# A fused two-block network on one core: TensorE without the constant products in front of its waits

## The chip, the cores and the metric

One core of a Trainium2 chip runs the whole program in one launch. The metric is device time in microseconds, the median of several runs; all inputs are packed on the host beforehand, and the weights (some 520 MB) are read from the chip's memory during the run.

## The reference, cut to what matters

Two residual blocks follow each other on 256 tokens of width 1024, in fp32, with a context of 256 more tokens. The constants that the change is about occur nowhere in it.

```python
def first_block(x, c, ctx, ...):                 # one layer
    mod = silu(c) @ w_ada + b_ada                # conditioning: 6 vectors of 1024, likewise for c_ctx
    hc = rmsnorm(ctx, norm1_w) * (1 + mod_c[1]) + mod_c[0]
    ctx_states = context_states(hc, w_in, ...)
    h = rmsnorm(x, norm1_w) * (1 + mod[1]) + mod[0]
    x = x + mod[2] * token_mixer(h, w_in, ..., w_out, ctx_states)       # gated linear attention, retention
    h2 = rmsnorm(x, norm2_w) * (1 + mod[4]) + mod[3]
    x = x + mod[5] * expert_choice_ffn(h2, w_router, w_gate, w_up, w_down)   # 16 experts, 32 tokens each
    return rmsnorm(x, final_norm_w)

def second_block(x, c, ctx, ...):                # two layers l = 0, 1
    hc, hx = modulate(rms_norm(h_ctx)), modulate(rms_norm(x))
    zc, zx = hc @ w_in[l], hx @ w_in[l]          # ten parts of width 256
    x = x + mod_x[2] * (concat(conv, diff_attention, spatial_gating, short_conv) @ w_out[l])
    x = x + mod_x[5] * (square(relu(modulate(rms_norm(x)) @ w1[l])) @ w2[l])
    # layer 0 does the same for the context
    return rms_norm(x, final_g)
```

## The kernel before, in words

Every engine has its own program, written out by hand, and they meet in semaphores. TensorE executes its instructions strictly in the order in which its program issues them. There is no planner: what stands behind a `wait_ge` waits too.

Features lie on the 128 partitions, so a tensor of 1024 features has eight tiles (`KT`). `mm` (line 888) issues every product, which is why nearly all rows of TensorE carry L889. Weights that matter for the precision are split by ScalarE (`w_hi`) and VectorE (`w_lo`) into two rounded parts, and so are the activations (`h_hi`, `h_lo`); `split_product` multiplies them in three products. The other products are plain fp32, and each leaves two matmul records in the trace.

The stages in order of time, on TensorE:

- The start. `norm_sums` adds squares over features by a product with a matrix of ones; `ada_rows` multiplies the conditioning vector with a 2 MB chunk of its weights; ScalarE copies that sum out (line 1778); `ada_columns` turns it into columns by products with only two columns each. Then the first projection begins: for each of eight tiles k it waits for `h_split`, the normed and modulated tile.
- The first mixer, to about 291 us, and its output projection (`project_half`).
- The second norm and the router, 291 to 322 us. `norm_sums(1, T)` (line 1274) sums, ScalarE takes the root (line 1783), VectorE the reciprocal (line 2298), VectorE and ScalarE make `h` (lines 2274 and 1790), and the router's eight products read it. The queue of weight transfers (SyncE's) holds back two expert tiles until TensorE's last conditioning products of this stage, and all further ones until TensorE has used up the tile that lies in their place.
- The 16 experts (`expert_step`), with the context's first layer (`ctx_step`) between their tiles, to about 1066 us.
- Layer 0 and layer 1 of the second block (loop over `layer`, line 1519): norm, projection, attention over eight units (`scores`, transposes, `weigh_values`), output projection (`pair_product(20, ...)`, which waits for `h_split`), and the wide feed-forward part.

`keep_busy(n, bank)` (line 963) issues n fp32 products of `ones` with `ident`, both constants, into a bank of PSUM whose contents nobody reads before they are overwritten. They wait for nothing and signal nothing. It stands at eight places of TensorE's program, two of which are passed in both layers: ten groups, 73 products. Each group stands directly before an instruction that waits.

| group | products | first record at, us | line | what the next instruction waits for |
|---|---|---|---|---|
| start 1 | 6 | 27.39 | 993 | ScalarE's copy of the conditioning sums |
| start 2 | 2 | 29.64 | 995 | transfer of the next conditioning chunk |
| start 3 | 2 | 38.73 | 1011 | ScalarE's copy |
| before the norm sums | 6 | 290.82 | 1273 | squares by VectorE and ScalarE |
| before the router | 14 | 293.02 | 1275 | `h` by VectorE and ScalarE |
| attention, layer 0 | 10 | 1153.69 | 1662 | exponentials by ScalarE |
| output projection, layer 0 | 8 | 1197.24 | 1701 | `h_split` by VectorE |
| start of layer 1 | 14 | 1415.47 | 1536 | `h_split` by VectorE |
| attention, layer 1 | 3 | 1494.66 | 1662 | exponentials by ScalarE |
| output projection, layer 1 | 8 | 1539.15 | 1701 | `h_split` by VectorE |

Of the kernel before, what the change touches and what calls it, by code (L numbers as in the profile page):

```python
# [24 lines left out]
P = 128  # L25
# [101 lines left out]
def build(nc, ap, out):  # L127
    with ExitStack() as ctx:
        TOTAL = 53003
        big = ctx.enter_context(nc.sbuf_tensor("big", [P, TOTAL], F32))  # L130
        PB = [ctx.enter_context(nc.psum_tensor(f"bank{i}", [P, 512], F32))[:, :] for i in range(8)]
# [3 lines left out]
        def S(name):  # L135
            if name not in sems:
                sems[name] = ctx.enter_context(nc.semaphore(name))
            return sems[name]
# [43 lines left out]
        def c0(name, *dims):  # L182
            return view(PERS + names2["c0"][0] + C0_AT[name][0], *dims)
# [18 lines left out]
        ident, ones, sel2 = c0("ident", P), c0("ones", P), c0("sel2", 4, 2)  # L202
# [678 lines left out]
        def _(pe):  # L881
# [6 lines left out]
            def mm(o, l, r, start=True, stop=True):  # L888
                return nc.tensor.matmul(o, l, r, start=start, stop=stop)  # L889
# [7 lines left out]
            def ada_rows(i):  # L897

                l_, _, b, c = ADA[i]
                if b.startswith("slot"):  # L900
                    s = int(b[4])
                    pe.wait_ge(S(f"slot_full{s}"), 16 * (used[s] + 1))
                    used[s] += 1
                else:
                    own_full[OWN_SEM[b]] += 1
                    pe.wait_ge(S("full_" + OWN_SEM[b]), 16 * own_full[OWN_SEM[b]])
                first, last = BATCHES[ada_batch(i)]
                if i == first and ada_last(i, ada_bank):
                    pe.wait_ge(S("ada_part"), ada_batch(ada_last(i, ada_bank) - 1) + 1)
                for kk in range(2):  # L910
                    for g in range(4):
                        k = 2 * g + kk
                        m = mm(PB[c][32 * g:32 * g + 32, :], csil_at(min(l_, 1), k, i - first), ada_buffer(b)[:, k, :],
                               i == first and kk == 0, i == last - 1 and kk == 1)
                m.then_inc(S("ada_ps"), 1)
                if i == last - 1:
                    ada_open.append(ada_batch(i))

            def ada_columns():

                while ada_open:
                    b = ada_open.pop(0)
                    first, last = BATCHES[b]
                    n = last - first
                    l_, j, _, _ = ADA[first]
                    cols = PB[3 if l_ else 7][:, 8 * j:8 * (j + n)].rearrange("p (n x) -> p n x", x=8)
                    if first in (4, 12):
                        pe.wait_ge(S("mod_out"), 4 + first // 12)
                    pe.wait_ge(S("ada_part"), b + 1)
                    for q in range(4):  # L930
                        m = mm(cols[:, :, 2 * q:2 * q + 2], part[:, b % 3, q * P:(q + 1) * P], sel2[:, 0:n, :])
                    m.then_inc(S("ada_cols"), 1)

            def ada_step(*chunks):

                ada_columns()
                for i in chunks:
                    ada_rows(i)

            def norm_sums(k, n):  # L940

                sq = sq_out if ROLLED.get(k) == "out" else h
                if k == 0:
                    order = range(KT)
                else:
                    order = [0, 1, 2, 3, 7, 4] if k == 3 else [0, 7]
                for x, t in enumerate(order):
                    if k == 0:
                        pe.wait_ge(S("sq_a"), min(t + 1, 4))
                        if t >= 4:  # L950
                            pe.wait_ge(S("sq_d"), t - 3)
                    elif k == 3:
                        pe.wait_ge(S("sq_a"), SQ_AT[3] + (2 * t + 2 if t < 4 else 12))
                        if t >= 4:
                            pe.wait_ge(S("sq_d"), SQ_D_AT[3] + (4 if t == 7 else 6))
                    elif t == 0:
                        pe.wait_ge(S("sq_d"), SQ_D_AT[k] + 6)
                    else:
                        pe.wait_ge(S("sq_a"), SQ_AT[k] + KT)
                    m = mm(PB[SS_BANK[k]][:, 0:n], ones, sq[:, t, 0:n], x == 0, x == len(order) - 1)  # L960
                m.then_inc(S("ss"), 1)

            def keep_busy(n, bank):

                for _ in range(n):
                    mm(PB[bank][:, 0:P], ones, ident)

            def bank_free(n):
                if n >= 4:
                    s, v = tiles.emptied(n - 4)  # L970
                    pe.wait_ge(s, v)
# [10 lines left out]
            def split_product(o, st, mv, first, last):  # L982

                mm(o, st[0], mv[0], first, False)
                mm(o, st[1], mv[0], False, False)
                return mm(o, st[0], mv[1], False, last)
# [3 lines left out]
            norm_sums(0, N2)  # L990
            for i in range(2):
                ada_step(i)
            keep_busy(6, 6)
            ada_columns()
            keep_busy(2, 6)
            ada_rows(2)

            def first_parts(p, k):
                return tuple(unit1(v, 2 * p + k // 4)[:, k % 4, :] for v in (w1_hi, w1_lo))
# [4 lines left out]
            for k in range(KT):  # L1004
                if k % 4 == 0:
                    pe.wait_ge(S("w_lo_ready"), k // 4 + 1 + LEAD)
                if k == 2:
                    ada_columns()
                if k == 4:
                    ada_rows(3)  # L1010
                    keep_busy(2, 6)
                    ada_columns()
                pe.wait_ge(S("h_split"), k + 1)
                w = first_parts(0, k)
                for x, (_, N, _, col, _, _, _) in enumerate(first):
                    m = split_product(PB[x][:, 0:N], tuple(v[:, col:col + P] for v in w),
                                      (hh1[k][:, 0:N], h_lo[k][:, 0:N]), k == 0, k == KT - 1)
                    if k == KT - 1:
                        m.then_inc(S("tile_in"), 1)
# [250 lines left out]
            used[W_OUT1_SLOT[1]] += 1  # L1270
            ada_columns()

            keep_busy(6, 1)
            norm_sums(1, T)
            keep_busy(14, 1)
            pe.wait_ge(S("tile_out_D"), tiles.owner.count("D"))
            for k in range(KT):
                pe.wait_ge(S("h_a"), k + 1)
# [251 lines left out]
            for layer in range(2):  # L1530
# [1 line left out]
                k0 = 3 + 2 * layer  # L1532
                norm_sums(k0, N2 if layer == 0 else T)

                if layer:
                    keep_busy(14, 5)

                def layer_norm_sums(r):

# [43 lines left out]
                def pair_product(j, ts, k, h_before, first, last):  # L1583

                    pe.wait_ge(S("h_split"), h_before + 1)
                    for x, t in enumerate(ts):
                        m = split_product(PB[t % 4][:, 0:nf], w_parts(j + x, k), (h_hi[k][:, 0:nf], h_lo[k][:, 0:nf]),
                                          first, last)
                        if last:
                            m.then_inc(S("tile_in"), 1)  # L1590
# [12 lines left out]
                def ada_cols(b):  # L1603

                    pe.wait_ge(S("ada2_part"), b + 1)
                    cols = PB[7][:, 256 + 16 * b:272 + 16 * b].rearrange("p (n x) -> p n x", x=4)
                    for q in range(2):
                        m = mm(cols[:, :, 2 * q:2 * q + 2], part2[:, q * P:(q + 1) * P], sel2)
                    m.then_inc(S("ada2_cols"), 1)
# [49 lines left out]
                scores(1)  # L1659
                for n in ADA2_GAP[layer][1:]:  # L1660
                    ada_step(n)
                keep_busy((10, 3)[layer], 6)
                for u, (s_, qt, hh) in enumerate(units):
                    if u + 2 < len(units):
                        scores(u + 2)
# [32 lines left out]
                for x in range(2, KT):  # L1698
                    if x == 4:
                        ada_cols(ADA2_LAST[layer])  # L1700
                        keep_busy(8, 5)
                    pair_product(20, ts, MIX_ORDER[x], hb + x, False, x == KT - 1)
                for q in range(2, KT):
                    unit_product(20 + q, nf, False, "D")
# [60 lines left out]
        def _(act):  # L1765
# [19 lines left out]
            def norm_shift(k):  # L1785
                a = NORMS[k][0]
                layer, _, row = NORM_SETS[a]
                for t in range(KT):
                    act.wait_ge(S("hn"), t + 1)
                    A(h[:, t, 0:T], h[:, t, 0:T], ACT.Identity, bias=modv[:, layer, row - 8 + t, 0:1]).then_inc(S("h_a"), 1)  # L1790
# [1414 lines left out]
```

## Time and profile before

| | |
|---|---|
| median of 3 runs | 1756.53 us (1756.2 to 1758.65) |
| the profiled execution | 1760.56 us |
| its span, first to last instruction | 1758.7 us |
| TensorE busy with matmuls | 1649.6 us (94%) |
| VectorE, ScalarE busy | 885.0 us (50%), 547.9 us (31%) |
| mean granted clock of TensorE | 0.982 of full speed |
| read from memory | 523.81 MB, 298 GB/s over the span |

All times of single instructions come from the one profiled execution, whose own time is some 4 us above the median of the runs. PE is TensorE's matmuls, PEld its weight loads, DVE is VectorE, ACT ScalarE. A matmul record overlaps the next one, so its own duration (about 280 ns at 2.4 GHz for 256 columns of a split product) is longer than the distance from start to start (about 120 ns). PEclk in a table of stretches is the clock that was granted to TensorE: 1.00 is 2.4 GHz, 0.50 is 1.2 GHz, and values between are a mean over the stretch.

### The profile page before, as it was taken

The numbers are of one execution on the slowest core, as the hardware profiler recorded it, in microseconds if no ns is written. First come the engines' busy times: TensorE is split into PE (matmuls) and PEld (weight loads), VectorE is DVE, ScalarE is ACT, GpSimd is POOL, SyncE is SP. The second block draws the span as 40 slices with busy tenths as digits, with TensorE's granted clock in tenths as the row PEclk, the third lists the DMA queues.
The fourth block names the chain that finished last, engine by engine and source line by source line (L and its number), as shares of the span: only waits on it lengthen the run. The fifth ranks groups of instructions, "written<-read, shape, count | busy, mean of one in ns | idle before, by whom it ended". The sixth has DMA issues, their size and how long they took to land.

```text
span 1758.7 us, 30282 instructions
## 1 busy us (share of the span) xinstructions
PE 1649.6 (94%) x12940; PEld 1254.9 (71%) x12940; DVE 885.0 (50%) x1718; ACT 547.9 (31%) x945; POOL 59.1 (3%) x112
## 2 busy tenths in 40 slices
PE   6999999999999898988999997999999999999997
PEld 3789776555555455555555554968999988699997
DVE  4414554324652211211122125996888787787776
ACT  3224422311410100000000004456555544564443
POOL 0000001100000000000000000000000000000000
PEclk9999999999999999999999997999999999999999
DMA  9853768899999999999999998463455352745430
GB/s 388 360 226 120 279 248 337 365 424 424 424 425 425 425 425 423 425 426 423 426 424 424 425 425 368 168 236 149 148 188 191 143 193 89 293 165 187 176 143 24
DMA packets 65589, 526.57 MB, mean 299 GB/s; under 512 B 6459, under 2 KB 15931, under 8 KB 28353
## 3 DMA queue, kind: packets, MB, share of 16 engines
q1 hardware_dynamic: 51312, 471.18, 66.0%
q0 software_dynamic: 14160, 53.70, 7.6%
q8 instruction: 90, 1.47, 0.3%
q14 instruction: 27, 0.21, 0.0%
HBM read 523.81 MB, written 1.05 MB: 298 GB/s over the span
## 4 chain that ended last, share of the span: by engine, by line
PE 63%; DMA 27%; DVE 7%; ACT 1%; issue 1%; SPq 0%; DVEq 0%
PE bank L889 63%; DMA big<-in_w_exp_down 10%; DMA big<-in_w_exp_gate 7%; DMA big<-in_w_exp_up 6%; DMA big<-in_w_ada 1%; DVE big L2861 1%; DMA big<-in_ada_half 1%; DVE w_lo L2260 1%; DVE big L2260 1%; DMA big<-in_ada_w 1%; DVE big L2918 1%; DVE big L2298 0%; DVE big L2993 0%; DVE big L2603 0%; DVE big L2977 0%
## 5 line engine op out<-in xcount | busy, mean ns | idle before, releaser
L889 PE MATMUL bank<-big 128*32 128x352 f32 (+10 forms) x7368 | 963.2, 417 | 89.6 <-DMA big<-in_w_exp_down 32.8
L889 PEld LDWEIGHTS bank<-big 128*32 128x32 f32 (+4 forms) x7368 | 577.3, 142 | 456.4 <-issue 281.7
L2260 DVE TENSOR_TENSOR w_lo<-big,w_hi 128x1024 fp32r<-128x1024 f32 x212 | 257.7, 1223 | 128.8 <-ACT w_hi L2220 53.1
L889 PE MATMUL bank<-h_lo,w_hi 128*128 128x256 f32 (+1 forms) x1040 | 297.2, 286 | 0.0
L889 PE MATMUL bank<-h_hi,w_hi 128*128 128x256 f32 (+1 forms) x896 | 257.0, 287 | 6.6 <-DVE h_lo L2291 3.7
L889 PE MATMUL bank<-h_hi,w_lo 128*128 128x256 f32 (+1 forms) x896 | 255.0, 285 | 0.0
L889 PEld LDWEIGHTS bank<-h_lo,w_hi 128*128 128x128 f32 x1040 | 199.5, 192 | 0.7
L2260 DVE TENSOR_TENSOR big<-big 128x256 f32<-128x256 f32 (+6 forms) x219 | 112.9, 523 | 152.7 <-ACT big L2055 130.3
L889 PEld LDWEIGHTS bank<-h_hi,w_hi 128*128 128x128 f32 x896 | 171.5, 191 | 10.7 <-DVE h_lo L2260 5.0
L2220 ACT ACTIVATE w_hi<-big 128x1024 fp32r<-128x1024 f32 x120 | 126.9, 1058 | 146.8 <-PE bank L889 146.8
L889 PEld LDWEIGHTS bank<-h_hi,w_lo 128*128 128x128 f32 x896 | 171.7, 192 | 0.7
L889 PE MATMUL bank<-raw_hi,w_hi 128*128 128x258 f32 x512 | 145.9, 285 | 0.0
L889 PE MATMUL bank<-raw_lo,w_hi 128*128 128x258 f32 x512 | 145.6, 284 | 0.0
L889 PE MATMUL bank<-raw_hi,w_lo 128*128 128x258 f32 x512 | 144.6, 282 | 0.0
L2603 DVE SCALAR_TENSOR_TENSOR big<-bank,big 128x256 f32<-128x256 f32 x128 | 53.1, 478 | 137.2 <-PE bank L889 137.2
L2754 DVE SCALAR_TENSOR_TENSOR big<-bank,big 128x256 f32<-128x256 f32 x72 | 31.9, 480 | 138.4 <-PE bank L889 138.4
L889 PEld LDWEIGHTS bank<-raw_hi,w_lo 128*128 128x128 f32 x512 | 97.9, 191 | 0.1
L889 PEld LDWEIGHTS bank<-raw_hi,w_hi 128*128 128x128 f32 x512 | 97.3, 190 | 0.1
L889 PEld LDWEIGHTS bank<-raw_lo,w_hi 128*128 128x128 f32 x512 | 97.0, 189 | 0.0
L2079 ACT ACTIVATE w_hi<-big 128x1024 fp32r<-128x1024 f32 x64 | 67.2, 1054 | 36.5 <-PE bank L889 36.5
L3012 DVE SCALAR_TENSOR_TENSOR big<-bank,big 128x256 f32<-128x256 f32 x144 | 67.5, 480 | 18.1 <-PE bank L889 18.1
L889 PE MATMUL bank<-w_hi,h_lo 128*128 128x256 f32 x272 | 76.2, 280 | 0.0
(263 smaller groups left out, 1363.0 us busy)
## 6 DMA issues: line engine op xcount, KB each, us to landing
big<-in_w_exp_gate SPq DMA_DIRECT2D x64, 1408.0 KB, 22.0
big<-in_w_exp_up SPq DMA_DIRECT2D x64, 1408.0 KB, 21.5
big<-in_w_exp_down SPq DMA_DIRECT2D x48, 1536.0 KB, 22.3
big<-in_mlp_w SPq DMA_DIRECT2D x32, 2048.0 KB, 7.8
big<-in_w_in SPq DMA_DIRECT2D x17, 2048.0 KB, 11.2
big<-in_u_w POOLq DMA_DIRECT2D x64, 512.0 KB, 9.2
big<-in_w_ada SPq DMA_DIRECT2D x12, 2048.0 KB, 13.1
big<-in_ada_w SPq DMA_DIRECT2D x12, 2048.0 KB, 9.4
```

The source lines that it names most:

```text
L889: return nc.tensor.matmul(o, l, r, start=start, stop=stop)
L2079: A(proj_split(w_hi, j), proj_unit(layer, j) if j < 28 else w_unit(j - 28), ACT.Copy) \
L2220: A(round_split(w_hi, m), w_unit(m), ACT.Copy).then_inc(S("w_hi_ready"), 1)
L2260: return V.tensor_tensor(o, a, b, op)
L2603: i_ = V.scalar_tensor_tensor(resid[:, t, 0:T], PB[5 + t // 2 % 2][:, (t % 2) * T:(t % 2 + 1) * T], modv[:, 0, 40 + t, 0:1], resid[:, t, 0 ...
L2754: return V.scalar_tensor_tensor(c_x[:, dt, :], src, modv[:, 1, row + dt, 1:2], c_x[:, dt, :], ALU.mult, ALU.add)
L2861: i_ = V.scalar_tensor_tensor(acc[:, m, :], win, sc, acc[:, m, :], ALU.mult, ALU.add)
L2918: i_ = V.reduce_max(s4[:, c_:c_ + 1], PB[2 * (u % 2) + comp], AX.X, negate=True)
L3012: return V.scalar_tensor_tensor(resid[:, dt, 0:T], bank[:, 0:T], modv[:, 1 + layer, row + dt, 0:1], resid[:, dt, 0:T], ALU.mult, ALU.add)
```

## The change

The helper and all its calls go. Nothing is put in their place, and no wait or signal is changed.

```diff
@@ -960,11 +960,6 @@
-            def keep_busy(n, bank):
-
-                for _ in range(n):
-                    mm(PB[bank][:, 0:P], ones, ident)
-
@@ -990,9 +985,7 @@
             norm_sums(0, N2)
             for i in range(2):
                 ada_step(i)
-            keep_busy(6, 6)
             ada_columns()
-            keep_busy(2, 6)
             ada_rows(2)
@@ -1008,7 +1001,6 @@
                 if k == 4:
                     ada_rows(3)
-                    keep_busy(2, 6)
                     ada_columns()
@@ -1270,9 +1262,7 @@
             ada_columns()
 
-            keep_busy(6, 1)
             norm_sums(1, T)
-            keep_busy(14, 1)
             pe.wait_ge(S("tile_out_D"), tiles.owner.count("D"))
@@ -1532,8 +1522,6 @@
                 norm_sums(k0, N2 if layer == 0 else T)
 
-                if layer:
-                    keep_busy(14, 5)
@@ -1659,7 +1647,6 @@
                 for n in ADA2_GAP[layer][1:]:
                     ada_step(n)
-                keep_busy((10, 3)[layer], 6)
                 for u, (s_, qt, hh) in enumerate(units):
@@ -1698,7 +1685,6 @@
                     if x == 4:
                         ada_cols(ADA2_LAST[layer])
-                        keep_busy(8, 5)
                     pair_product(20, ts, MIX_ORDER[x], hb + x, False, x == KT - 1)
```

## Rows read from the trace of the kernel before

**Rows 1.** The page: busy time by engine; shares of the chain that ended last.

```profile
PE 1649.6 (94%) x12940; PEld 1254.9 (71%) x12940; DVE 885.0 (50%) x1718; ACT 547.9 (31%) x945; POOL 59.1 (3%) x112
...
PE 63%; DMA 27%; DVE 7%; ACT 1%; issue 1%; SPq 0%; DVEq 0%
```

**Rows 2.** Instruction groups by form, TensorE: count, busy us, mean ns, idle before.

```profile
L889 PE MATMUL bank<-big 128*128 128x128 f32 x354 | 47.1, 284 | 2.1 <-DVE big L2260 0.8 <-DVE big L2977 0.8
```

**Rows 3.** Stretches: length; busy of PE, PEld, DVE, ACT, POOL (count); PEclk, DMA share, GB/s.

```profile
38.73:42.69 3.96, 1.76 (x17) 1.49 (x13) 1.83 (x7) 1.50 (x3) 2.30 (x4) 0.84 0.97 414
42.69:48.00 5.31, 5.31 (x24) 5.19 (x24) 4.66 (x8) 2.92 (x4) 0.00 (x0) 0.50 1.04 424
52.00:58.00 6.00, 6.00 (x54) 6.00 (x52) 3.39 (x4) 1.64 (x3) 0.00 (x0) 1.00 1.00 417
311.70:317.90 6.20, 6.20 (x16) 4.83 (x16) 0.88 (x5) 1.79 (x3) 0.90 (x2) 0.50 1.00 409
505.63:509.05 3.42, 0.27 (x4) 0.00 (x0) 3.35 (x6) 1.44 (x3) 0.00 (x0) 1.00 0.99 413
1413.58:1416.99 3.41, 3.39 (x12) 3.04 (x13) 1.57 (x2) 1.59 (x4) 0.00 (x0) 0.50 0.25 36
```

**Rows 4.** Timeline of the start: start us, us, instruction, count [idle before, releaser].

```profile
24.55 5.78 PE L889 MATMUL bank<-big 128*128 128x2 f32 x48 [0.72 <-ACT big L1778]
...
31.09 1.92 PE L889 MATMUL bank<-big 128*32 128x512 f32 x16 [0.76 <-DMA big<-in_w_ada]
...
38.86 0.60 ACT L1778 ACTIVATE big<-bank 128x512 f32<-128x512 f32 x1 [1.57 <-PE bank L889]
...
42.69 0.58 PE L889 MATMUL bank<-hh,w_hi 128*128 128x256 f32 x1 [2.12 <-DVE h_lo L2354]
```

**Rows 5.** The chain of waits over the whole span: start us, us, piece.

```profile
42.69 39.79 PE bank L889 x288
...
1200.58 200.78 PE bank L889 x1652
...
1420.12 71.36 PE bank L889 x548
```

**Rows 6.** Timeline, second norm and router.

```profile
291.54 0.42 ACT L1943 ACTIVATE big<-big 128x256 f32<-128x256 f32 x1 [3.04 <-DVE big L2556]
...
293.22 0.48 ACT L1783 ACTIVATE big<-bank,big 128x256 f32<-128x256 f32 x1 [1.18 <-PE bank L889]
...
296.04 3.30 ACT L1790 ACTIVATE big<-big 128x256 f32<-128x256 f32 x8 [2.34 <-DVE big L2274]
296.70 3.61 PE L889 MATMUL bank<-big 128*16 128x256 f32 x16 [0.39 <-ACT big L1790]
```

**Rows 7.** Stretches: before the first expert tile is used up, and within the experts.

```profile
320.00:325.00 5.00, 4.31 (x42) 2.43 (x44) 0.00 (x0) 3.15 (x5) 0.00 (x0) 1.00 0.42 170
...
600.00:800.00 200.00, 183.33 (x1389) 109.71 (x1387) 37.41 (x83) 11.91 (x28) 14.36 (x28) 1.00 1.01 425
```

**Rows 8.** Timeline, attention of layer 0.

```profile
1154.70 0.19 ACT L2144 ACTIVATION_READ_ACCUMULATOR big<-bank,big 128x1 f32 x1
...
1156.12 1.13 PE L889 MATMUL bank<-big 32*128 32x512 f32 x4
...
1158.42 0.69 DVE L2918 TENSOR_REDUCE big<-bank 128x1 f32<-128x512 f32 x1
```

**Rows 9.** Timeline, output projection of layer 0.

```profile
1196.88 2.39 PE L889 MATMUL bank<-big 128*128 128x8 f32 x20
1200.58 0.39 PE L889 MATMUL bank<-h_hi,w_hi 128*128 128x256 f32 x1 [1.30 <-DVE h_lo L2260]
```

**Rows 10.** Timeline, start of layer 1.

```profile
1413.60 5.89 PE L889 MATMUL bank<-big 128*128 128x256 f32 x32 [3.62 <-DVE big L2260]
1420.12 0.35 PE L889 MATMUL bank<-h_hi,w_hi 128*128 128x256 f32 x1 [0.63 <-DVE h_lo L2291]
```

**Rows 11.** Timeline, attention of layer 1.

```profile
1495.46 0.20 ACT L2144 ACTIVATION_READ_ACCUMULATOR big<-bank,big 128x1 f32 x1
```

## The prediction, made before the changed kernel was run

> **What bounds the kernel now.** I read the page first: its busy line and its chain of waits. TensorE is busy for 94% of the span and holds 63% of the chain; a transfer holds 27% [rows 1]. So TensorE sets the end, except in the expert stage, and removed TensorE work looks like a gain at once. The removed work is 73 fp32 products of 128 columns that nobody reads. Each leaves two matmul records, so 146 of the 354 records of that form, at 47.1 us / 354 = 0.133 us each: 19.4 us [rows 2]. The question is whether any of it lies on the path. I located each group in the timeline by its record count. All ten stand directly before an instruction that waits for another engine or a transfer. Removing them lengthens a wait's idle time and does not bring its end forward.
>
> Then I read the granted clock stretch by stretch, since this is what such work can change. 24 matmuls at 1.2 GHz took 5.31 us (0.221 us each); 54 of the same kind at 2.4 GHz took 6.00 us (0.111 us). Before the first stretch TensorE had been busy for only 1.76 of 3.96 us, and idle for the last 2.12 us of it [rows 3, 4]. It had been busy for 0.27 of 3.42 us at 505.63:509.05, after which it also stood at 1.2 GHz. The low stretches that matter differ in length: 1413.58:1416.99 is a whole one, 3.4 us, and 311.70:317.90 the busy part of one, 6.2 us [rows 3]. Where TensorE works all through, half of such a stretch is lost: 1.7 us for the short one, 3.1 us for the long one. Those are my two prices for a fall of the clock.
>
> **The change, wait by wait.** Nothing is added and nothing moved; no semaphore is touched, so the only effects are what stood behind these products in TensorE's order, and the clock after a longer idle time.
>
> *Start, A (6, 2 and 2 products).* The first eight lie among the two-column products that begin at 24.55, ahead of the conditioning product that a transfer releases at 31.09 [rows 4]. The transfer sets 31.09, so the eight cost nothing today. Without them TensorE has some 3.8 us (27.3 to 31.09) with nothing but eight two-column records. The nearest row is 38.73:42.69, and there the clock fell, with more work in it. I expect a fall, and the 16 records from 31.09 (1.92 us today) and the projection behind them at half speed: +1.7 us, since the chain stays on TensorE from there [rows 4, 5]. The last two products stand at 38.7, and ScalarE's result, which the next product needs, comes no earlier than they end; the clock falls behind this place already today and costs (5.31 / 2) 2.7 us. A fall later or shorter than today's can give up to 0.9 us back. Bounds +0.7 and +2.7; I take +1.5.
>
> *Before the router, B (6 and 14).* ScalarE's last square ends at 291.96 and its root starts at 293.22; the four records between need 4 x 0.226 = 0.9 us (16 such take 3.61 us), so the six products delay the sums by some 0.3 us: a gain of 0.3. The fourteen behind them fill the time in which root, reciprocal and shift are made; without them TensorE is idle from about 292.8 until 296.4, 3.6 us. That is a longer idle time than the 2.12 us of the start, so I expect a fall, and the router's 3.61 us run mostly at half speed: +1.7 (short stretch) to +3.1 (long one); I take 2.2, less 0.3, so +1.9 [rows 6]. Does it reach the end? The expert stage is bound by transfers (share 1.01 at 600:800), but at 320:325 the share is 0.42: the queue has run dry and waits for TensorE to free the first tiles. A delay of the router delays the restart, and everything behind it, one for one [rows 7].
>
> *Attention, C (10 in layer 0, 3 in layer 1).* In layer 0 ScalarE has finished the first exponentials at 1154.89 (1154.70 + 0.19), and the ten products hold the next scores back to 1156.12. VectorE, which reads these scores at 1158.42, works without a break before that, so I count the 1.2 us as nothing; if that cover were thin it would be a gain of up to 1.2 [rows 8]. The idle time that opens is 1.2 us, shorter than any before which I found a fall. In layer 1 ScalarE is done at 1495.66, and the three products (0.8 us) are over when it is: no gain [rows 11]. A fall in either layer would be partly absorbed by TensorE's waits for VectorE: up to +1.0 each. I take +0.3 for both.
>
> *Output projections, D (8 in each layer).* The 20 records from 1196.88 are four of the columns' products and the 16 of this change; the next matmul waits for VectorE until 1200.58. Without them TensorE is idle from about 1197.35, 3.2 us, all of it empty. Behind it stand 200.78 us of TensorE in one piece in the chain, in layer 1 the pattern repeats, so nothing hides a slow clock [rows 5, 9]. The idle time lies between the 2.12 us and the 3.4 us that were followed by falls. Bounds 0 (no fall) and +3.1 each; I take the short stretch, +1.7 each, +3.4 together.
>
> *Start of layer 1, E (14).* TensorE idles for 3.62 us before 1413.60, and the clock is at 1.2 GHz from 1413.58 to 1416.99 already today. The norm's four records and the 28 of this change run through this slow stretch (32 records, 5.89 us) and bring the clock back before the layer's first real product at 1420.12, which waits for VectorE (0.63 us) [rows 3, 10]. Without them there is no matmul between about 1415.5 and 1420.12, so the clock is still low there and must be won back by real work, which is TensorE's own time in the chain [rows 5]. Bounds +1.2 and +3.1; near the short stretch: +2.1.
>
> Sum: 1.5 + 1.9 + 0.3 + 3.4 + 2.1 = +9.2 us. The low ends add up to 0.7 + 1.4 - 1.2 + 0 + 1.2 = +2.1, the high ends to 2.7 + 2.8 + 2.0 + 6.2 + 3.1 = +16.8. The profiled execution took 1760.56 us, 1.86 us more than its span of 1758.7; by it the change gives 1769.8. The runs shown have a median of 1756.53, 4.0 below it, which I put down to where the clock happens to fall in an execution; I add the 9.2 to the median: **1765.7 us**.
>
> Here a rule can be weighed. The runs (1756.2 to 1758.65) and the profiled execution (1760.56) differ by up to 4.4 us. The Trainium skill, "TensorE: Matmul & The Clock Gate", Part 1, What's actually happening, says that the clock's observation is free-running and does not start anew with a kernel. By that rule falls shift from execution to execution, and 9.2 is a mean over placements on the median; if placements were tied to the kernel's start, all executions would repeat the profile's and 1769.8 would be the forecast. The spread speaks for the rule, and no row settles it.
>
> **Rivals.**
> 1. *Only wholly idle and longer waits let the clock fall.* Then the two-column products of A and the 3.2 us of D hold it, and B and E remain: +4.0, 1760.5. For it: 3.2 us is shorter than the emptiest stretch of [rows 3]. Against it: the clock fell behind 38.73:42.69, with products in it. The Trainium skill, same page, Why this matters for your kernels, asks only that long idle gaps between bursts be avoided, which by itself is this rival; the row at 38.73 disagrees with it, and decides.
> 2. *The expert stage swallows what comes before it.* A and B vanish: +5.8, 1762.3. For it: share 1.01 for 200 us. Against it: 0.42 at 320:325 [rows 7].
> 3. *The other side: the products are in the way and the clock holds.* TensorE's queue is in order, so real work waits behind them: 0.3 us at B and 1.2 us in layer 0's attention. -1.5, 1755.0, no slower than before. It decides if 2.4 GHz is granted at 1200 to 1205 and at 296 to 300. For it: the waits of B and D are hardly longer than 3 us. Against it: E, where the clock is already low and only these products win it back.
>
> **How the numbers follow.** What a measurement of this kernel can tell from no change is about 0.2%, 3.5 us. Forecast (falls at A, B, D and E, +5.5 to +15): 0.66. Rival 1: 0.13. Rival 2: 0.12. Rival 3: 0.05. Worse than all of it, falls in the attention too: 0.04. Range 1759.0 to 1771.5: rival 1's value is inside, rival 3 and the high ends are not. Slower by over 0.2% (above 1760.04): 0.64 of the forecast's, 0.07 of rival 1, 0.08 of rival 2 and the 0.04, which is 0.83. Within 0.2%: 0.14. Faster: 0.03, the better part of rival 3 with an execution's luck.
>
> **What would show it.** In the changed kernel's profile 146 records are gone, the mean granted clock is below 0.982, and the number of low stretches rises. A: 1.2 GHz at the conditioning product around 31. B: the router's 16 records take over 5 us in place of 3.61. D: matmuls 0.22 us apart for some 3 us from the first product after each of the two waits. E: the same from the first product of layer 1. C: VectorE's times in the attention unchanged. Wrong it would be if the clock stays up after the 3.2 us waits of D in both layers, or if the router's delay is gone by the end of the expert stage.

## The result and the profile after

The changed kernel takes 1766.54 us (median of 5 runs, 1762.47 to 1767.58); the kernel before took 1756.7 us beside it (5 runs, 1756.2 to 1758.65). The ratio is 1.0042 with an interval of 1.0028 to 1.0057: slower by 7.4 us (4.9 to 10.0). The two medians alone are 9.8 us apart; the text goes by the ratio, as the record gives it with its interval. A second timing of the same kernel gave 1.0044 (1.0030 to 1.0058). The forecast was 1765.7, by falls of TensorE's clock behind the waits. The profiled execution took 1763.93 us, its span is 1762.1 us, the mean granted clock 0.981.

The page and the by-form group of the changed kernel, against [rows 1, 2]: 146 records and 15.0 us of TensorE's busy time are gone, and the span is 3.4 us longer.

```profile
PE 1634.6 (93%) x12794; PEld 1238.8 (70%) x12794; DVE 884.9 (50%) x1718; ACT 547.2 (31%) x945; POOL 59.1 (3%) x112
...
PE 63%; DMA 27%; DVE 7%; ACT 1%; issue 1%; SPq 0%; DVEq 0%; ACTq 0%
```

```profile
L889 PE MATMUL bank<-big 128*128 128x128 f32 x208 | 29.1, 290 | 1.0 <-DVE big L2246 0.8
```

Stretches of the changed kernel (columns as in [rows 3]; PEclk is the third from the right). They are the start, the router, the place at which the clock was low before (311 to 318), two of the expert stage, attention of layer 0, the wait of layer 0's output projection and what follows it, and the start of layer 1.

```profile
28.50:35.36 6.86, 6.12 (x29) 3.06 (x29) 5.38 (x15) 2.96 (x7) 0.00 (x0) 0.50 1.02 432
294.82:301.64 6.82, 5.57 (x14) 1.96 (x15) 3.30 (x9) 4.58 (x9) 0.00 (x0) 0.50 1.01 428
313.00:316.00 3.00, 2.78 (x16) 2.32 (x16) 1.68 (x7) 0.65 (x2) 1.69 (x4) 1.00 1.01 417
320.00:325.00 5.00, 4.31 (x47) 2.16 (x49) 0.00 (x0) 2.71 (x4) 0.00 (x0) 1.00 0.99 373
600.00:800.00 200.00, 181.21 (x1372) 108.86 (x1376) 37.38 (x83) 11.52 (x27) 14.25 (x27) 1.00 1.01 425
1154.86:1161.81 6.95, 6.95 (x34) 3.81 (x32) 6.81 (x19) 2.86 (x7) 0.00 (x0) 0.51 0.46 178
1197.00:1201.10 4.10, 0.91 (x9) 0.81 (x7) 4.06 (x5) 2.88 (x7) 0.00 (x0) 1.00 0.00 0
1201.10:1206.00 4.90, 4.90 (x41) 4.90 (x42) 2.38 (x5) 2.42 (x7) 0.00 (x0) 1.00 0.92 321
1413.80:1420.70 6.90, 2.14 (x5) 1.28 (x6) 5.01 (x8) 2.80 (x6) 0.00 (x0) 0.54 0.49 190
1420.70:1425.00 4.30, 4.30 (x23) 4.30 (x23) 4.30 (x11) 2.86 (x6) 0.00 (x0) 0.55 1.02 427
```

TensorE's timeline of the changed kernel at the same places, against [rows 4, 6, 9, 10]. Start us, us, instruction, count, idle before it.

```profile
28.24 1.63 PE L889 MATMUL bank<-big 128*128 128x2 f32 x8 [2.33 <-ACT big L1764]
30.61 3.64 PE L889 MATMUL bank<-big 128*32 128x512 f32 x16 [0.74 <-DMA big<-in_w_ada]
...
296.07 6.12 PE L889 MATMUL bank<-big 128*16 128x256 f32 x15 [3.51 <-ACT big L1776]
...
1197.40 0.51 PE L889 MATMUL bank<-big 128*128 128x8 f32 x4
1201.10 0.39 PE L889 MATMUL bank<-h_hi,w_hi 128*128 128x256 f32 x1 [3.19 <-DVE h_lo L2246]
...
1414.11 1.88 PE L889 MATMUL bank<-big 128*128 128x256 f32 x4 [3.61 <-DVE big L2246]
1420.44 0.55 PE L889 MATMUL bank<-h_hi,w_hi 128*128 128x256 f32 x1 [4.45 <-DVE h_lo L2277]
...
1545.86 0.39 PE L889 MATMUL bank<-h_hi,w_hi 128*128 128x256 f32 x1 [3.16 <-DVE h_lo L2246]
```

The reader is to see four things. At the start and at the router, a low clock now covers real work: 3.64 us in place of 1.92, and 6.12 in place of 3.61. At the start of layer 1 the wait of 4.45 us leaves the clock low, and the layer's first real products run at 0.55. At the output projections the wait is 3.19 and 3.16 us, as forecast, and *in this execution* the clock holds (1.00 from 1201.10 on). And in layer 0's attention the clock fell, where none was forecast.

The low stretches move between executions, so one profile isn't enough. The mean granted clock comes with every run. Over the 82 executions of the kernel before that ran beside the experiments, it and the time go together: the nine with 0.980 to 0.982 took 1759.98 to 1763.05 us, the three with 0.989 or 0.990 took 1755.03 to 1755.43.

| kernel | executions | mean granted clock | mean us |
|---|---|---|---|
| before | 82 | 0.9848 | 1758.1 |
| the change, both timings | 11 | 0.9774 | 1766.0 |
| more products (below) | 12 | 0.9888 | 1755.2 |

At 1.2 GHz for a share s of the span the mean is 1 - s/2. So 0.9848 is some 53 us at the low level and 0.9774 some 80 us. What went is the clock: some 27 us more of low clock, and the time is 8 us longer. The two profiles themselves show little of it: 0.982 before and 0.981 after, and ten low stretches in the one trace, eleven in the other.

For single places I subtracted the start time of each VectorE instruction in the kernel before from that of the same instruction in each profile. The table gives how much that lag grew over each place, us ("with": mean over the profiles of kernels that have the products there, the one before as 0; "without": each profile that lacks them, the changed kernel's first). The two kernels that add products are left out of it, and at D the two that have narrow products there.

```
place (us in the kernel before)   with    without
A  start, 30 to 62               -0.6    +0.84  +0.73  +0.45
B  router, 291 to 300             0.0    +2.55  +2.04  +2.20  +2.20
   behind the router, 300 to 332 -0.8    -2.85  -1.26  -1.27  -1.27
   expert stage, 332 to 1071     -0.8    -1.57  -0.83  -0.76  -0.79
D  layer 0, 1195 to 1401          0.0     0.00  +1.53  +1.55
D  layer 1, 1537 to 1741          0.0     0.00  +2.70  +1.48
E  layer 1 starts, 1417 to 1430   0.0    +1.43  +2.07  +2.12
```

### The profile page after: what moved, and what is told of

It reads as the page before. It is cut to its first block, busy times and chain, and to the rows that moved or that the text cites. A ratio compares the mean times of both kernels' runs of the same rounds, so it can differ in the third digit from the quotient of the medians.

```text
span 1762.1 us, 29990 instructions
## 1 busy us (share of the span) xinstructions
PE 1634.6 (93%) x12794; PEld 1238.8 (70%) x12794; DVE 884.9 (50%) x1718; ACT 547.2 (31%) x945; POOL 59.1 (3%) x112
## 4 chain that ended last, share of the span: by engine, by line
PE 63%; DMA 27%; DVE 7%; ACT 1%; issue 1%; SPq 0%; DVEq 0%; ACTq 0%
PE bank L889 62%; DMA big<-in_w_exp_down 12%; DMA big<-in_w_exp_gate 7%; DMA big<-in_w_exp_up 5%; DVE big L2847 2%; DMA big<-in_w_ada 1%; DVE w_lo L2246 1%; DMA big<-in_ada_w 1%; DVE big L2246 1%; DMA big<-in_ada_half 1%; DVE big L2284 0%; DVE big L2979 0%; DVE big L2589 0%; DVE big L2904 0%; DVE big L2722 0%
## 5 line engine op out<-in xcount | busy, mean ns | idle before, releaser
L889 PE MATMUL bank<-big 128*32 128x352 f32 (+8 forms) x7222 | 948.3, 419 | 100.2 <-DMA big<-in_w_exp_down 33.4
L889 PEld LDWEIGHTS bank<-big 128*32 128x32 f32 (+3 forms) x7222 | 560.7, 141 | 467.7 <-issue 280.2
```

## The experiments

Ratios are to the kernel before on the same chip, with a 95% interval; us are the ratio times 1757.

**The start and the router (A and B) undone of their products.**

```diff
-            keep_busy(6, 6)        # A, line 993
-            keep_busy(2, 6)        # A, line 995
-                    keep_busy(2, 6)    # A, line 1011
-            keep_busy(6, 1)        # B, line 1273
-            keep_busy(14, 1)       # B, line 1275
```

> The constant products are taken out only ahead of the expert stage (6, 2, 2 at the start and 6 and 14 before the router); those of the second block stay. My theory, a slower clock behind the lengthened waits, with the delay carried through the expert stage one for one: +1.5 and +1.9, so +3.4 us on the median; in the profile 1.2 GHz at the conditioning product around 31 us and at the router's 16 records (over 5 us in place of 3.61). Rival 2, the transfer-bound expert stage swallows it: the same low clock in the profile, but 0 us in the end, with the first expert tiles later and the end of the stage where it was. Rival 3, the products were in the way: -0.3 us and no low clock at either place.

Measured: 1760.95 us, ratio 1.0015 (1.0006 to 1.0024, 12 executions): +2.6 us (1.1 to 4.2). The 16 records of the conditioning product took 2.81 us in place of 1.92:

```profile
30.82 2.81 PE L889 MATMUL bank<-big 128*32 128x512 f32 x16 [1.33 <-DMA big<-in_w_ada]
```

What follows: products that all stand before the expert stage are worth time at the end. The stage did not swallow all of it.

**The output projections (D).**

```diff
-                        keep_busy(8, 5)
```

> Only the 8 products ahead of the output projection's wait are taken out, in both layers. In the one profile of the fully changed kernel the clock held through both of these waits, against my forecast. My theory: it falls in most executions, +1.7 us for each that does, +3.4 on the median, and the profile shows matmuls 0.22 us apart for some 3 us after at least one of the two waits. Rival 1, an empty wait of 3.2 us is too short for a fall: 0 us and 2.4 GHz behind both waits. Rival 3: 0 us too, since VectorE sets the end of the wait.

Measured: 1761.57 us, ratio 1.0023 (1.0012 to 1.0033, 12): +4.0 us (2.1 to 5.8). In this profile the clock fell in both layers. Stretches of layer 0: the wait, the first products, the fall. The last line is layer 1.

```profile
1195.20:1198.49 3.29, 0.09 (x1) 0.00 (x0) 3.25 (x5) 2.08 (x6) 0.00 (x0) 1.00 0.00 0
1198.49:1199.90 1.41, 1.41 (x11) 1.41 (x12) 0.96 (x3) 0.38 (x2) 0.00 (x0) 1.00 0.75 151
1199.90:1203.30 3.40, 3.40 (x18) 3.40 (x17) 0.48 (x1) 0.98 (x2) 0.00 (x0) 0.50 0.93 381
1541.20:1548.10 6.90, 6.11 (x28) 6.11 (x29) 2.60 (x10) 1.89 (x5) 0.00 (x0) 0.51 0.82 299
```

In layer 0 the fall comes 1.4 us after the first product: 18 matmuls in 3.40 us at 0.50, behind 11 that took 1.41. The low stretch of 3.4 us cost 1.5 us by the table, the one of 6.8 us in layer 1 cost 2.7.

**The start of layer 1 (E).**

```diff
-                if layer:
-                    keep_busy(14, 5)
```

> Only the 14 products at the start of layer 1 are taken out. My theory: the clock is already low there and real work has to win it back, +2.1 us (1.2 to 3.1); the profile shows 1.2 GHz at the first products of layer 1 in every execution, since nothing else could have raised it. Rival, the projection there is bound by VectorE's tiles and not by TensorE: the low clock shows, but the end of the projection keeps its time, 0 us.

Measured: 1760.03 us, ratio 1.0010 (1.0001 to 1.0019, 11): +1.8 us (0.2 to 3.3). TensorE's timeline has the form of the changed kernel's, norm, 4.45 us idle, first product at the low clock:

```profile
1412.21 2.08 PE L889 MATMUL bank<-big 128*128 128x256 f32 x4 [3.60 <-DVE big L2258]
1418.74 0.55 PE L889 MATMUL bank<-h_hi,w_hi 128*128 128x256 f32 x1 [4.45 <-DVE h_lo L2289]
```

**The attention (C), both layers.**

```diff
-                keep_busy((10, 3)[layer], 6)
```

> Only the products in the attention are taken out (10 in layer 0, 3 in layer 1). My theory: +0.3 us, no fall in most executions, no gain, since VectorE is the bound there. But the profile of the fully changed kernel has 1.2 GHz in the attention of layer 0. Second theory from that: the fall is the rule in layer 0 and costs 1 to 2 us. Rival 3, the products hold the scores back: down to -1.2 us, with VectorE's reductions of the third unit earlier than 5.6 us after the first.

Measured: 1760.64 us, ratio 1.0013 (1.0001 to 1.0026, 12): +2.3 us (0.2 to 4.6), against a forecast of 0.3. The clock fell in the stretch:

```profile
1154.00:1157.00 3.00, 2.03 (x16) 1.11 (x20) 2.61 (x8) 3.00 (x10) 0.00 (x0) 0.99 0.87 309
1157.00:1160.40 3.40, 3.40 (x22) 2.29 (x16) 3.29 (x11) 0.65 (x2) 0.00 (x0) 0.50 0.39 116
```

Here it cost nothing: the lag to the kernel before is -0.64 us at 1148 and at 1401. So this profile does not show the 2.3 us by which the runs are slower.

**Many narrow products in place of the eight wide ones (D).** This measures products that stand in the way, and whether matmuls of any width hold the clock.

```diff
-                        keep_busy(8, 5)
+                        for _ in range(24):
+                            mm(PB[5][:, 0:2], ones, ident[:, 0:2])
```

> The kernel before, but ahead of the output projection's wait, in both layers, the 8 products of 128 columns become 24 products of 2 columns (48 records in place of 16), which fill the same wait with instructions and hardly any columns. If any matmul holds the clock (rival 1, only empty waits count), it stays at 2.4 GHz behind both waits and the time is that of the kernel before. My theory: such products do not hold it, as the clock fell behind the two-column products of the start; it falls as without the constants, and the time is that of the kernel that lacks them there, +4 us as measured there. 48 records of 0.12 us are 5.8 us and the wait is 3.2 us long, so up to 2.6 us more in each layer if they issue at 0.12 us; at 0.06 us they fit.

Measured: 1769.53 us, ratio 1.0066 (1.0053 to 1.0079, 6): +11.6 us (9.3 to 13.9). Timeline, then stretches, of both ends of the narrow products in layer 0:

```profile
1193.11 6.41 PE L889 MATMUL bank<-big 128*128 128x8 f32 x52
1199.38 0.56 PE L889 MATMUL bank<-h_hi,w_hi 128*128 128x256 f32 x1
```

```profile
1193.11:1198.24 5.13, 5.13 (x49) 5.13 (x47) 4.62 (x7) 2.87 (x7) 0.00 (x0) 1.00 0.22 45
1198.24:1205.05 6.81, 6.81 (x33) 6.81 (x33) 0.48 (x1) 0.74 (x1) 0.00 (x0) 0.50 0.68 277
```

Two columns cost as much as 128: 52 records, 48 of them of this edit, in 6.27 us (1193.11 to 1199.38), 0.12 us each (0.133 in [rows 2]). The wait behind the columns' products ends 3.70 us after their start in the changed kernel (1197.40 to 1201.10), so 2.6 us stood in the way. And the clock fell at 1198.24 while TensorE was issuing them back to back; the page calls it busy through all of 5.13 us. The lag grew by 5.1 us in each layer.

**Fewer narrow products, so that they fit the wait (D).**

```diff
-                        keep_busy(8, 5)
+                        for _ in range(12):
+                            mm(PB[5][:, 0:2], ones, ident[:, 0:2])
```

> The run with 24 two-column products ahead of the output projection's wait held real work up, as a record took 0.13 us and the 48 filled 6 us of a wait of 3.2. Here it is 12 of them in each layer, 24 records, 3.1 us, which fit. Rival 1, any matmul holds the clock: the time of the kernel before, 2.4 GHz behind both waits. My theory, matmuls of hardly any columns don't: a fall at or behind at least one of the two waits, and the time of the kernel without them, +4 us (2.1 to 5.8).

Measured: 1761.85 us, ratio 1.0024 (1.0014 to 1.0035, 8): +4.2 us (2.5 to 6.1), as with no products there (+4.0). Timeline and stretch of layer 0:

```profile
1197.37 3.18 PE L889 MATMUL bank<-big 128*128 128x8 f32 x28
1201.07 0.58 PE L889 MATMUL bank<-h_hi,w_hi 128*128 128x256 f32 x1 [0.52 <-DVE h_lo L2261]
```

```profile
1200.87:1204.30 3.43, 3.23 (x15) 3.23 (x16) 1.15 (x4) 0.57 (x2) 0.00 (x0) 0.50 0.77 229
```

TensorE waited for VectorE for 0.52 us only, nothing stood in the way, and the clock fell all the same. In layer 1 it held. VectorE's lag grew by 1.4 us in layer 0 and by nothing in layer 1. So a wait filled with matmuls was not enough: with 16 records of 128 columns the clock held here in each of the eight profiles that have them, with 24 of two columns it fell in one layer of two.

**The router alone (B).** The same edit as the first, lines 1273 and 1275 only.

```diff
-            keep_busy(6, 1)
-            keep_busy(14, 1)
```

> Only the 6 and 14 products before the router are taken out. Together with the run that lacked these and the start's it splits that run's +2.6 us. My theory: +1.9 us here (the low clock for most of the router's 16 records, carried through the expert stage), so most of the 2.6. Rival: the start is the one that counts (its delay of 1.3 to 1.8 us shows at 40 us in both profiles), and the router's delay is lost, 0 to +1 us here.

Measured: 1758.97 us, ratio 1.0004 (0.9995 to 1.0013, 12): +0.7 us (-0.9 to +2.3), not told from nothing. Its timeline and stretch show the delay nevertheless:

```profile
295.00 5.98 PE L889 MATMUL bank<-big 128*16 128x256 f32 x16 [3.51 <-ACT big L1788]
```

```profile
293.00:296.50 3.50, 1.50 (x4) 0.59 (x5) 3.46 (x8) 2.15 (x6) 0.00 (x0) 0.50 0.99 418
313.50:316.90 3.40, 3.40 (x10) 2.64 (x9) 0.00 (x0) 1.19 (x2) 0.00 (x0) 0.50 1.00 413
```

Of the 2.2 us at the router, 0.9 is given back by 332: the mean step behind the router is -1.7 without and -0.8 with the products. It depends on a second fall, near 311 to 317. Where that low stretch is 6.8 us long, as in the kernel before [rows 3], the step behind the router is 0 (0 to -0.1 in two more profiles); where it is 3.4 us, as here, it is -1.3 to -1.5 (seven profiles, with and without the products); in the changed kernel's first profile there is none (1.00 at 313:316), and the step is -2.85. The other 1.3 us stays: through the expert stage the mean step is -1.0 without and -0.8 with them.

**The attention of layer 0 alone (C).**

```diff
-                keep_busy((10, 3)[layer], 6)
+                if layer:
+                    keep_busy(3, 6)
```

> Only the 10 products in the attention of layer 0 are taken out; layer 1 keeps its 3. The run without both measured +2.3 us (0.2 to 4.6), where I had forecast 0.3, and three profiles without them all have a fall in layer 0's attention, which cost 1.6, 0 and 0 us there. First theory: layer 0 is the place of all of it, +2.3 us. Second: the falls there cost 0 or 1.6 by where they come, some 0.5 us on the mean, and the rest of the 2.3 is layer 1 or the scatter of the runs.

Measured: 1758.67 us, ratio 1.0007 (0.9998 to 1.0016, 11): +1.2 us (-0.4 to +2.8). The clock fell in layer 0's attention in all four profiles that lack the products, and in none of the others. It cost 1.6 us in one (the changed kernel, 1148 to 1195), whose low stretch was 6.95 us, and nothing in the three in which it was 3.4 us.

**The change once more**, the whole diff. It asks how far one profile can be trusted.

> The changed kernel once more, on the same chip as the single parts. If the parts are independent, its time is the kernel before plus their sum as measured (2.6, 4.0, 1.8 and 2.3, in all 10.7 us); if they share falls it is less. Its profile is one more sample of each wait: the clock at the start, at the router and at the start of layer 1 should be low again; behind the output projections' waits, where it held in the first profile and fell in the run without these products, it can be either.

Measured: 1766.85 us, ratio 1.0044 (1.0030 to 1.0058, 6). This profile has a clock of 0.975, and falls at both D waits. Stretches: attention; the wait of layer 0's projection; what follows it; start of layer 1; behind the wait of layer 1's projection.

```profile
1159.90:1163.30 3.40, 3.40 (x22) 2.37 (x16) 3.29 (x11) 0.76 (x2) 0.00 (x0) 0.50 0.46 104
1200.00:1203.24 3.24, 0.47 (x4) 0.47 (x5) 3.20 (x6) 1.94 (x6) 0.00 (x0) 1.00 0.00 0
1204.30:1207.70 3.40, 3.40 (x18) 3.40 (x17) 0.55 (x2) 1.16 (x3) 0.00 (x0) 0.50 0.90 371
1416.00:1429.50 13.50, 7.74 (x30) 6.87 (x31) 11.17 (x24) 7.21 (x14) 0.00 (x0) 0.50 0.68 271
1549.00:1552.40 3.40, 3.40 (x18) 3.40 (x17) 0.41 (x4) 0.08 (x1) 0.00 (x0) 0.50 0.80 318
```

The same program with the same wait of 3.2 us holds the clock in one execution and loses it in another. Together the products are worth 7.7 us (5.3 to 10.2), the four parts removed alone add up to 10.7. The intervals of the parts, combined, leave some 3.6 us on that sum, so it is not told whether they add up or share falls.

**More products in other waits.** If the products pay by the clock, further ones must too, where the kernel before still falls: the start (39 to 48 us), before layer 0 of the second block (1065 to 1092), the start of layer 1.

```diff
                     ada_columns()
+                    keep_busy(8, 6)
...
             scatter(E - 1, 0)
+            keep_busy(6, 4)
             pe.wait_ge(S("acc_done"), 2 * E - 1)
             scatter(E - 1, 1)
+            keep_busy(6, 4)
             pe.wait_ge(S("acc_done"), 2 * E)
...
+                if layer:
+                    keep_busy(10, 0)
                 norm_sums(k0, N2 if layer == 0 else T)
...
+                if layer == 0:
+                    keep_busy(10, 5)
                 for g, group in enumerate(proj2_tiles(layer)):
```

> The kernel before with more constant products, where its own profile and those of the runs so far show the clock fallen on TensorE's path: 8 more at the start (after the columns of the second half, 2.1 us idle), 6 before the last scatter and 6 after it (1.8 us idle each, then 12 records of the layer's norm at half speed, 8.3 us), 10 before layer 0's first product (3.0 us idle), 10 before the norm sums of layer 1 (3.6 us idle). My theory: the same mechanism as in the change, with the other sign; the norm's 12 records at full speed save some 3 us, the other three places up to 1.7 each where the clock holds: -5 us, 1753 us, and 2.4 GHz through 1067 to 1093. Rival: these falls start in the sparse end of the expert stage before my products begin, so the clock is low there anyway: -1 to -2 us. Rival 3, products in the way: slower than before.

Measured: 1754.89 us, ratio 0.9983 (0.9974 to 0.9992, 12): -3.0 us (-4.6 to -1.4). It beats both kernels, by less than the -5 us expected. Places that were low before, now:

```profile
41.40:48.20 6.80, 6.58 (x54) 4.74 (x53) 5.97 (x11) 4.09 (x7) 0.00 (x0) 1.00 1.01 407
308.10:314.90 6.80, 6.80 (x19) 5.49 (x19) 1.57 (x7) 1.77 (x3) 1.59 (x4) 0.50 1.01 408
1069.50:1092.00 22.50, 19.49 (x144) 14.61 (x141) 20.53 (x36) 15.49 (x29) 0.00 (x0) 1.00 0.90 375
1408.00:1414.00 6.00, 4.59 (x39) 4.38 (x38) 5.40 (x9) 2.34 (x6) 0.00 (x0) 1.00 0.76 280
```

There are 54 matmul records at 41.40:48.20 at 1.00, a few of them constants, where 24 took 5.31 us at 0.50; and the clock is 1.00 before layer 0 of the second block and at the start of layer 1. The stretch near 311, to which nothing was added, is low as before.

**And seventeen more in the short waits** of the router, the scatter and the feed-forward part of layer 1, on top of the last kernel.

```diff
+            keep_busy(2, 1)          # before routed 1
+                    keep_busy(4 - n, 1)  # before htm_out, n = 2, 3
+            keep_busy(1, 1)          # before routed 5, and before routed 6
+            keep_busy(2, 4)          # before ye_out, E
+                    keep_busy(8, 1)  # before norm_sums(7)
```

> The kernel with more constant products that measured -3.3 us, with 16 more in places where its own profile still shows a fall: 2, 2, 1, 1 and 1 in the waits between router and expert input (fall at 308 to 315), 2 before the last expert's first scatter (1066) and 8 before the last norm's sums (1745). Theory: the fall at 308 goes, which cost up to 3.1 us on the input products behind it, and is carried through the expert stage: -1 to -3 us more, 1752 to 1754 us. Rival 3, in waits of only 0.2 to 0.7 us the products are in the way of the selection's chain, 0.1 us each: +0.5 us or no gain over the other.

Measured: 1755.89 us, ratio 0.9986 (0.9977 to 0.9996, 11): -2.5 us (-4.0 to -0.7). No gain over the last kernel, though the mean clock rose once more (0.989 to 0.990). The fall near 311 is gone, and behind the router the lag of its profile falls by 2.8 us, against nothing in the last kernel's. By 1071 us both profiles have nearly the same lead on the kernel before, 4.5 and 4.9 us. The eight products ahead of the last norm's sums stand in the way: VectorE has made the last squares by 1743.89, 16 of the 20 records below are the products' and run, at 0.12 us each, until some 1744.7, and the lag grows by 0.6 us there.

```profile
300.00:320.00 20.00, 18.46 (x123) 12.52 (x126) 8.68 (x30) 10.22 (x20) 7.69 (x12) 1.00 0.85 342
1742.82 2.81 PE L889 MATMUL bank<-big 128*128 128x128 f32 x20
```

What ate the rest of the gain was not measured by itself.

## Why the prediction was right, and where it was not

The sum and the sign held: forecast +9.2, measured +7.4 and +7.7 by the two ratios. That the median, 1766.54, lies so near to 1765.7 is in part luck: C was 2.0 too low, A and B together 0.8 too high, and which of the falls happen differs between executions. By parts, forecast and measured alone:

| part | forecast | removed alone | interval |
|---|---|---|---|
| A and B | +3.4 | +2.6 | 1.1 to 4.2 |
| C | +0.3 | +2.3 | 0.2 to 4.6 |
| D | +3.4 | +4.0 | 2.1 to 5.8 |
| E | +2.1 | +1.8 | 0.2 to 3.3 |
| sum | +9.2 | +10.7 | |

*A and B.* The falls are at the places named, at 31 us and at the router, whose 16 records took 6.0 us and more in place of 3.61. The router's step was 2.0 to 2.6 us, against 1.9 in the working. The gain of 0.3 in it is there, but smaller: VectorE's reciprocal (at 293.73 in the kernel before) comes 0.17 us earlier in all four profiles without the six products. What the working left out is that a delay at the router is given back in part, 0.9 us on the mean. A's own share by time is 2.6 - 0.7 = 1.9, with the wide intervals of both. The low bound that the working gives for A, 0.7, would be 1.7 - 0.9 = 0.8 by its own terms.

*Through the expert stage* the delay was carried, but not by the row I argued from. The 0.42 at 320:325 [rows 7] is 0.99 in the changed kernel, so there the queue did not run dry. In the other three profiles that lack B it paused, for less long (share 0.64 to 0.70 at 322:328, where the kernel before has 0.48). And by the sign that I had set, the changed kernel's profile alone would have spoken against me, since it is 2.33 us *ahead* of the one before at 1071. Only against the other profiles is it seen that 1.6 us on average go between 300 and 1071 in kernels with the products too. The first experiment's +2.6 (1.1 to 4.2) at the end speaks against rival 2, by which A and B vanish. For B alone that is not shown by time (-0.9 to +2.3), only by the lags.

*D.* Forecast 1.7 per layer; where the clock fell it cost 1.5, 1.6, 2.7 (the long stretch) and 1.5, where it held nothing. These are near the two prices of the working, 1.7 and 3.1. It fell at both places in two profiles of three that lack the products, and at neither in the changed kernel's first. "Wrong if the clock stays up in both layers" was met there, and two more profiles and 12 timed executions say that it was the execution. The sign was badly chosen: it asked one profile for what happens in a share of them. The fall also does not begin at the first product after the wait, as I wrote, but in layer 0 of two profiles 1.4 us and more behind it.

*E.* Forecast 2.1, steps of 1.4, 2.1 and 2.1. The mechanism (a clock already low is not won back by four records) is as the rows show it.

*C is the step that was mis-sized.* It rested on two readings, and both were wrong. The first is the wait. I counted 1.2 us, from 1154.89 on, where ScalarE has finished its first exponentials. But the next scores waited for the second: in the changed kernel they start at 1154.55, right behind ScalarE's end at 1154.49, after TensorE was idle for 1.84 us. In the kernel before the same instruction ends at 1155.56, so the ten products held the scores back by some 0.5 us and not by 1.2. In order: the kernel before, then the changed one.

```profile
1155.36 0.20 ACT L2144 ACTIVATION_READ_ACCUMULATOR big<-bank,big 128x1 f32 x1
...
1154.29 0.20 ACT L2130 ACTIVATION_READ_ACCUMULATOR big<-bank,big 128x1 f32 x1
1154.55 8.74 PE L889 MATMUL bank<-big 32*128 32x512 f32 x48 [1.84 <-ACT big L2130]
1150.00:1154.86 4.86, 2.46 (x26) 1.06 (x28) 4.40 (x9) 3.64 (x9) 0.00 (x0) 1.00 0.21 49
```

The second is the comparison. I wrote that 1.2 us is shorter than any idle time before which I had found a fall, and took 2.12 us from 38.73:42.69. That row has 0.84 as its clock, so the fall lies inside it. Cut in two, the row shows it:

```profile
38.73:41.40 2.67, 1.76 (x16) 1.48 (x12) 0.72 (x4) 0.60 (x1) 2.26 (x4) 1.00 0.97 411
41.40:42.69 1.29, 0.00 (x1) 0.00 (x1) 1.11 (x4) 0.91 (x2) 0.04 (x1) 0.51 0.98 419
```

TensorE had been idle since 40.57 (2.12 us before 42.69), so for some 0.8 us, when the clock fell. The length of one gap was no measure, and without the products in layer 0's attention the clock fell in 4 of 4 profiles. TensorE was busy there for 2.03 of 3.00 us, and in the changed kernel for 2.46 of the 4.86 before the fall, with gaps of 0.60 and 1.84 us; the ten products had filled the second. Which property of such a stretch decides, no run takes apart. What it costs is half settled: layer 0 alone gave +1.2 (-0.4 to +2.8), both layers +2.3. In layer 1's attention the clock fell with the products (three profiles) and without (the changed kernel's first), and the lag grew there by 0.8 to 1.6 us; in two profiles without them it held. So no share of layer 1 is shown.

*Rival 1* (only wholly idle and longer waits) fell twice: by +4.0 for D, and by the narrow products, with which TensorE was idle for 0.52 us, or not at all, and lost the clock. *Rival 3* (the products are in the way) fell, since the whole change is slower and no removal made the kernel faster; its mechanism is real, as the 24 narrow products show with 2.6 us per layer, but the eight wide ones end 1.30 us before the wait does [rows 9]. The rule that the clock's observation is free-running and does not start anew with a kernel (the Trainium skill, "TensorE: Matmul & The Clock Gate", Part 1, What's actually happening) fits: the same program fell at D in one profile and not in the other. Forecasting on the median, and not on the profile's own time, was the right use of it.

## What to carry to other kernels

Work that nobody reads can still be on the path, through the clock of the engine that sets the end: before removing or adding it, look at the granted clock behind each wait, find the moment at which it fell, and do not judge by the length of one gap. Filler in a wait must end before the wait does, and matmuls as such were not enough here: products of two columns took as long as those of 128 and did not hold the clock. An effect that falls in a share of the executions needs many of them (or the mean clock of each run), not one profile.

## What the runs showed of the hardware that was not expected

- The clock fell while TensorE issued matmuls of two columns without a break (low from 1198.24, after 49 records in 5.13 us that the profile counts as wholly busy), and elsewhere when TensorE had been idle for 0.8 us only (at 41.4).
- A matmul record of fp32 took 0.12 to 0.13 us from one to the next with 2 columns and with 128.
- The same binary took 1754.58 to 1763.05 us over 82 executions, with a mean clock from 0.990 down to 0.980.
- Some 27 us more of low clock went with 8 us more of time: less than the half that a busy TensorE would lose. A low stretch of 3.4 us cost 0 in the attention and 1.5 us behind the output projection's wait.
